# A two-layer decoder trunk on one core: rotary halves swapped by transfers, and the retention's chunk output by full-width matmuls

## The chip, the core and the metric

One Trainium2 chip, and one of its cores. The time is device time in microseconds from the start to the end of an execution. The profile is one execution, taken by the hardware profiler. The engines are PE (TensorE, with PEld for its weight loads), DVE (VectorE), ACT (ScalarE), POOL (GpSimd) and SP (SyncE, which issues most transfers).

## The reference, cut to what matters

The program is a trunk of two layers over 1024 tokens of width 1024, in float32. Each layer mixes tokens in four branches (short convolution, latent attention, spatial gating, retention), merges them by gates, and then mixes channels. Two branches turn their queries and keys by position: the attention the last 32 of each head's 96 channels, the retention all 64. The retention works in chunks of 128 tokens with a state that is carried on.

```python
def rotary(x, positions):
    ...
    x1, x2 = xf[..., :half], xf[..., half:]
    return jnp.concatenate([x1 * cos - x2 * sin, x2 * cos + x1 * sin], axis=-1).astype(x.dtype)

def retention_mixer(q, k, v, g, positions, ret_g):
    ...
    scores = jnp.einsum('bnihd,bnjhd->bnhij', qc, kc) * decay
    o_inner = jnp.einsum('bnhij,bnjhd->bnihd', scores, vc)
    kv_chunk = jnp.einsum('bnjhd,bnjhe->bnhde', kc * k_decay[:, :, None], vc)
    ...
    def step(state, kv_n):
        return state * chunk_decay + kv_n, state
    ...
    o_cross = jnp.einsum('bnihd,bnhde->bnihe', qc * q_decay[:, :, None], prev)
    o = head_layer_norm((o_inner + o_cross).reshape(B, S, H, dk), ret_g).reshape(B, S, MIX_W)
```

## The kernel before

The program is a sequence of phases with a barrier between them: for each layer a front phase, an attention phase, a back phase and a channel mixer. Inside a phase every engine has its own queue, written out by hand, and semaphores tie the queues together. Channels lie on the 128 partitions and tokens along them.

**Half-blocks.** The large products are float32 products made of three passes (L259, L260, L261), with 128 output channels as a block `j`. A block is two halves of 512 tokens, and a half-block is 24 passes of 128x512. Its weights go through a pipeline: SP loads `w_raw`, ACT rounds it into `w_hi`, POOL subtracts into `w_lo`. Small work is written between half-blocks, by a function `beside` on each engine.

**Front phase.** Blocks 4 to 11 carry the attention's four heads, two blocks each, in four steps behind their half-blocks: `up` (the head's query and key from the latents, L460 and L463), `sums` (sums of squares for the norm, L315), the spread of the inverse root (L321), and `rotate` (L477). DVE normalises the head (L792) between steps three and four. `rotate` multiplies the 32 rotary rows by a permutation matrix with signs, so that the two halves of 16 rows change places in PSUM. DVE multiplies this by the sine table into `sined` (L801), POOL has multiplied the unswapped rows by the cosine table (L657), and adds both (L663, the turn). ACT copies and squares the next head (L584 to L592), and its squares wait for the turn of the head before, as they share a buffer.

**Back phase.** 32 gate blocks, each half followed by the product with the branch weights `w_br` (L1314) and by one step `g` of other work. Steps 7 to 10 turn the two query tiles and two key tiles of the retention (`r_turn`, L1205; then L1475 and L1478 on DVE, L1173 on POOL). From step 11 on, each chunk `c` of the retention takes two steps: transposes of keys and values (L1217) together with the output of the chunk before, then key-value product (L1226) and scores (L1236). The output of a chunk (`r_chunk_out`) is made for each of four heads by a product of values and scores (L1249) and, from chunk 1 on, one of state and decayed queries (L1252). Each has a result of 64 rows, so the heads go to the upper or the lower half of the PSUM partitions. A drain of PE follows, whose end tells ACT that the output is there.

Of the kernel before, what the change touches and what calls it, by code (L numbers as in the profile page):

```python
# [31 lines left out]
P = 128  # L32
# [28 lines left out]
(K_ID, K_ONE, K_BLK, K_PRET, K_PMLA, K_NEG, K_TRI, K_LOW) = [P * i for i in range(8)]  # L61
K_DEC = 8 * P
# [8 lines left out]
K_N = K_EPS + 1  # L71


def constants():
# [8 lines left out]
    def swap(first, half, col):  # L83

        for j in range(half):
            c[first + half + j, col + first + j] = -1.0
            c[first + j, col + first + half + j] = 1.0

    swap(0, HD // 2, K_PRET)
    swap(HD, HD // 2, K_PRET)  # L90
    swap(QKN, QKR // 2, K_PMLA)
# [20 lines left out]
    c[:, K_EPS] = EPS  # L112
    return c
# [236 lines left out]
def front_phase(nc, m, a, l):  # L350
# [34 lines left out]
    def flat(t):  # L385
# [5 lines left out]
             "up", "rope_in", "q_in", "q_squared", "q_summed", "q_root", "q_inv", "q_spread", "normed", "q_turned",  # L391
# [3 lines left out]
    with phase(nc, *names) as (block, s):  # L395
# [6 lines left out]
        def _(sp):  # L402
# [5 lines left out]
            def spill(j):  # L408
                sp.wait_ge(s.evicted, ended(j, 1))
                i = j - SPILL0  # L410
                sp.dma_start(a.rows[P * i:P * i + P, :], flat(stage[j % 2])).then_inc(stored[j % 2], 16)

# [35 lines left out]
            for j in range(2, NFRONT):  # L448
                load(j)
                if SPILL0 <= j - 3 < CONV0:  # L450
                    spill(j - 3)
# [4 lines left out]
        def _(pe):  # L456
# [15 lines left out]

            def rotate(n):
                for q in range(2):
                    pe.wait_ge(s.normed, 2 * n + q + 1)
                    for half in range(NHALF):
                        last = pe.matmul(m.ps[RR, 2 + 2 * q + half, :], cst[RR, K_PMLA + QKN:K_PMLA + QK],  # L477
                                         qk[n][RR, q, half * HALF:(half + 1) * HALF], start=True, stop=True)
                    last.then_inc(s.q_turned, 1)

            def beside(j, half):
# [17 lines left out]
                if step == 0:  # L499
# [3 lines left out]
                    else:  # L503
                        pe.wait_ge(s.sined, 2 * n)
# [9 lines left out]
                else:  # L514
                    rotate(n)
# [45 lines left out]
        def _(act):  # L561
# [6 lines left out]
            def sine(t):  # L568
# [3 lines left out]
                act.activation(m.table[:, 2 * (1 - t) + 1, :], red[t][:, :], ACT.Sin).then_inc(s.sines, 1)  # L572
# [75 lines left out]
        def _(pool):  # L648
# [38 lines left out]
        def _(dve):  # L687
# [1904 lines left out]
```

## Time and profile before

| | |
|---|---|
| median of 3 runs | 5506.73 us (5505.9 to 5511.57) |
| the profiled execution, its own time from first to last instruction (the span) | 5506.5 us |
| mean granted TensorE clock | 0.980 |

The span and the median differ by 0.2 us, so nothing of size lies around the span. The profile page gives each engine's busy time over the span. The trace gives single instructions with start and length; rows that follow each other on one line and one tile are merged (x8 is eight instructions), and a bracket at a row's end is the time that the engine was idle ahead of it and who ended that. A float32 product that is not split into three passes shows as two matmul records, so a product of two halves of 512 columns is four records.

### The profile page before, as it was taken

The page shows a single profiled execution, that of the slowest core. Times are in us where ns is not written, and L with a number is a line of the kernel's source. Part 1 is how long each engine was busy: PE and PEld are TensorE (multiplying, and loading weights), DVE is VectorE, ACT ScalarE, POOL GpSimd, SP SyncE. Part 2 cuts the span into 40 slices and gives each one's busy share as a digit, 9 for nine tenths or more (in the row PEclk, how much of TensorE's full clock was granted, in tenths as well). Part 3 has the DMA queues.
Part 4 walks back from the last instruction along what each step waited for, and adds up shares of the span by engine and source line. Part 5 has one row for each costly group of instructions (what it writes and reads, how often), then busy time and mean ns, then how long its engine had stood idle before and what let it go on. Part 6 is the DMA issues. An engine that isn't in the chain of part 4 may idle for free. (4 is left out here: it accounts for less than half of the span.)

```text
span 5506.5 us, 71366 instructions
## 1 busy us (share of the span) xinstructions
PE 5251.4 (95%) x29584; PEld 4415.1 (80%) x29585; DVE 2747.0 (50%) x2536; ACT 1809.8 (33%) x1615; POOL 754.9 (14%) x329
## 2 busy tenths in 40 slices
PE   7999999999999899999995999999999999999995
PEld 5677667778788767766774999989899999998985
DVE  7335247443624632523334545445575457854566
ACT  3113121132222221412123333334463336643354
POOL 1411111134444332021111000000000000000001
PEclk9999999999999999999998999999999999999997
DMA  5211124323635612021125555556695559965578
GB/s 180 80 54 41 42 75 113 124 88 107 196 98 146 187 60 71 16 62 42 48 95 187 189 194 194 189 177 213 206 329 190 192 195 315 360 209 193 188 249 306
DMA packets 810438, 853.72 MB, mean 155 GB/s; under 512 B 19250, under 2 KB 732082, under 8 KB 809906
## 3 DMA queue, kind: packets, MB, share of 16 engines
q1 hardware_dynamic: 802274, 820.18, 45.8%
q0 software_dynamic: 4608, 16.78, 0.8%
q10 hardware_dynamic: 3408, 14.68, 0.8%
q8 instruction: 106, 1.74, 0.1%
q14 instruction: 42, 0.34, 0.0%
HBM read 793.90 MB, written 57.67 MB: 155 GB/s over the span
## 5 line engine op out<-in xcount | busy, mean ns | idle before, releaser
L259 PE MATMUL banks<-h_hi,w_hi 128*128 128x512 f32 x2432 | 994.3, 409 | 55.2 <-DVE h_lo L739 24.7
L259 PE MATMUL banks<-e_x_hi,e_w_hi 128*128 128x256 f32 x3584 | 1015.4, 283 | 9.7 <-DVE e_w_lo L2269 9.7
L260 PE MATMUL banks<-e_x_lo,e_w_hi 128*128 128x256 f32 x3584 | 1014.9, 283 | 0.0
L261 PE MATMUL banks<-e_x_hi,e_w_lo 128*128 128x256 f32 x3584 | 1014.9, 283 | 0.0
L260 PE MATMUL banks<-h_lo,w_hi 128*128 128x512 f32 x2432 | 956.4, 393 | 0.0
L261 PE MATMUL banks<-h_hi,w_lo 128*128 128x512 f32 x2432 | 956.1, 393 | 0.0
L2269 DVE TENSOR_TENSOR e_w_lo<-e_raw,e_w_hi 128x2048 fp32r<-128x2048 f32 x340 | 764.0, 2285 | 190.3 <-ACT e_w_hi L2207 190.3
L2207 ACT ACTIVATE e_w_hi<-e_raw 128x2048 fp32r<-128x2048 f32 x340 | 647.1, 1911 | 498.8 <-PE banks L261 488.1
L259 PEld LDWEIGHTS banks<-e_x_hi,e_w_hi 128*128 128x128 f32 x3584 | 688.9, 192 | 11.1 <-DVE e_w_lo L2269 10.9
L260 PEld LDWEIGHTS banks<-e_x_lo,e_w_hi 128*128 128x128 f32 x3584 | 688.9, 192 | 0.2
L261 PEld LDWEIGHTS banks<-e_x_hi,e_w_lo 128*128 128x128 f32 x3584 | 688.8, 192 | 0.0
L259 PEld LDWEIGHTS banks<-h_hi,w_hi 128*128 128x128 f32 x2432 | 462.2, 190 | 205.9 <-issue 72.5
L260 PEld LDWEIGHTS banks<-h_lo,w_hi 128*128 128x128 f32 x2432 | 463.4, 191 | 103.5 <-issue 13.2
L261 PEld LDWEIGHTS banks<-h_hi,w_lo 128*128 128x128 f32 x2432 | 462.2, 190 | 100.1
L2414 DVE TENSOR_TENSOR e_w_lo<-e_raw,e_w_hi 128x2048 fp32r<-128x2048 f32 x168 | 382.4, 2290 | 252.2 <-ACT e_w_hi L2214 252.1
L2214 ACT ACTIVATE e_w_hi<-e_raw 128x2048 fp32r<-128x2048 f32 x168 | 321.9, 1916 | 372.2 <-PE banks L261 371.3
L259 PE MATMUL banks<-e_w_hi,e_hid_hi 128*128 128x512 f32 x1120 | 436.8, 390 | 0.0
L261 PE MATMUL banks<-e_w_hi,e_hid_lo 128*128 128x512 f32 x1120 | 435.8, 389 | 0.0
L260 PE MATMUL banks<-e_w_lo,e_hid_hi 128*128 128x512 f32 x1120 | 435.8, 389 | 0.0
L2391 DVE TENSOR_TENSOR e_act<-e_act,banks 128x512 f32<-128x512 f32 (+1 forms) x168 | 100.5, 598 | 572.3 <-PE banks L261 572.3
L253 POOL TENSOR_TENSOR w_lo<-w_raw,w_hi 128x1024 fp32r<-128x1024 f32 (+1 forms) x136 | 324.0, 2383 | 448.1 <-ACT w_hi L248 448.1
L2498 POOL DMA_INDIRECT c_ya<-y_scratch,slot x8 | 12.8, 1594 | 2499.5 <-issue 2473.2
(311 smaller groups left out, 7153.8 us busy)
## 6 DMA issues: line engine op xcount, KB each, us to landing
e_raw<-in_moe_w_dram SPq DMA_DIRECT2D x510, 1024.0 KB, 5.9
w_raw<-in_ffn_w_dram SPq DMA_DIRECT2D x120, 512.0 KB, 3.9
w_raw<-in_w_in_dram SPq DMA_DIRECT2D x108, 512.0 KB, 4.0
f_ada_raw<-in_ada_w_dram SPq DMA_DIRECT2D x48, 512.0 KB, 4.9
g_ada_raw<-in_ada_w_dram SPq DMA_DIRECT2D x32, 512.0 KB, 4.1
e_io<-row_scratch SPq DMA_DIRECT2D x13, 1024.0 KB, 7.5
x_scratch<-x_res SPq DMA_DIRECT2D x24, 512.0 KB, 2.7
row_scratch<-stage SPq DMA_DIRECT2D x24, 512.0 KB, 2.6
```

The lines of the kernel that those rows point to most:

```text
L253: pool.tensor_tensor(m.w_lo[b][:, 0:kt, :], m.w_raw[b][:, 0:kt, :], m.w_hi[b][:, 0:kt, :].bitcast(F32), ALU.subtract).then_inc(s.lo_ready, 1)
L259: pe.matmul(out, wh, rh, start=first, stop=False)
L260: pe.matmul(out, wh, rl, start=False, stop=False)
L261: return pe.matmul(out, wl, rh, start=False, stop=last)
L2207: act.activation(flat(w_hi[u]), flat(raw[n % RING]), ACT.Copy).then_inc(s.hi_ready, 1)
L2214: act.activation(flat(w_hi[c % 4]), flat(raw[n % RING]), ACT.Copy).then_inc(s.hi_ready, 1)
L2269: eng.tensor_tensor(flat(w_lo[u]), flat(raw[n % RING]), flat(w_hi[u]).bitcast(F32), ALU.subtract).then_inc(lo_sem[u], 1)
L2391: dve.tensor_tensor(act_t[h][:, 0:width], act_t[h][:, 0:width], m.ps[:, 2 + h, 0:width], ALU.mult).then_inc(s.hid, 1)
L2414: dve.tensor_tensor(flat(w_lo[c % 4]), flat(raw[n % RING]), flat(w_hi[c % 4]).bitcast(F32), ALU.subtract).then_inc(s.lo2, 1)
L2498: pool.indirect_dma_start(dst[:, :], None, a.y_rows[0:SLOTS, :], bass.IndirectOffsetOnAxis(ap=m.slot[:, t, q:q + 1].bitcast(U32), axis=0)) ...
```

## The change

Three things change. In the front phase, SP swaps the two halves of 16 rows of each normalised head by two transfers from `qk` into `sined`, and DVE multiplies `sined` by the sine table in place. In the back phase, the retention's query and key tiles are loaded a second time from the scratch rows in DRAM, in pieces of 32 rows with the halves exchanged, into `r_sine`, which DVE multiplies in place. The signs that stood in the permutation matrices are applied to the sine tables once, as a scale of ACT's sine. The third: the tile of values gets a block of 64 zero columns between the two heads of a pair, and the state becomes a 128x128 tile with two blocks of 64x64 on its diagonal. So one product with 128 rows covers two heads, the heads' results add up in PSUM, and the drain is gone. The key-value product becomes two products of 128x128. The state's update is four operations of 64 rows in place of two of 128, and four fills with zeros are added per layer.

```diff
+K_SMLA = K_EPS + 1
+K_SRET = K_SMLA + 1
+K_N = K_SRET + 1
...
+    c[:, K_SMLA] = np.where(i % QKR < QKR // 2, -1.0, 1.0)
+    c[:, K_SRET] = np.where(i % HD < HD // 2, -1.0, 1.0)
...
+            def swap_halves(n):
+                sp.wait_ge(s.normed, 2 * n + 2)
+                if n:
+                    sp.wait_ge(s.done, n)
+                mid = QKN + QKR // 2
+                sp.dma_start(sined[QKN:mid, :, :], qk[n][mid:QK, :, :]).then_inc(s.swapped, 16)
+                sp.dma_start(sined[mid:QK, :, :], qk[n][QKN:mid, :, :]).then_inc(s.swapped, 16)
 
...
+                n = (j - HEAD0 - 4) // 2
+                if (j - HEAD0) % 2 == 0 and 0 <= n < NG:
+                    swap_halves(n)
...
-            def rotate(n):
-                for q in range(2):
-                    pe.wait_ge(s.normed, 2 * n + q + 1)
-                    for half in range(NHALF):
-                        last = pe.matmul(m.ps[RR, 2 + 2 * q + half, :], cst[RR, K_PMLA + QKN:K_PMLA + QK],
-                                         qk[n][RR, q, half * HALF:(half + 1) * HALF], start=True, stop=True)
-                    last.then_inc(s.q_turned, 1)
 
...
-                        pe.wait_ge(s.sined, 2 * n)
+                        pe.wait_ge(s.normed, 2 * n)
...
-                else:
-                    rotate(n)
...
-                pool.wait_ge(s.q_turned, 2 * n + 2)
...
+                dve.wait_ge(s.swapped, 32 * (n + 1))
                 for q in range(2):
-                    dve.wait_ge(s.q_turned, 2 * n + q + 1)
-                    if n and q == 0:
-                        dve.wait_ge(s.done, n)
-                    dve.tensor_tensor(sined[RR, q, :], flat(m.ps[RR, 2 + 2 * q:4 + 2 * q, :]), m.table[RR, 3, :], ALU.mult).then_inc(s.sined, 1)
+                    dve.tensor_tensor(sined[RR, q, :], sined[RR, q, :], m.table[RR, 3, :], ALU.mult).then_inc(s.sined, 1)
...
-    vt = [m.place(f"rt_vt{l}{b}", [P, MIX], F32, R + (94 + b) * KB) for b in range(2)]
+    vt = [m.place(f"rt_vt{l}{b}", [P, 2, 3, HD], F32, R + at * KB) for b, at in enumerate((94, 142))]
...
-    state = [m.place(f"rt_state{l}{b}", [P, 2, HD], F32, R + 140 * KB + 512 * b) for b in range(2)]
+    state = [m.place(f"rt_state{l}{b}", [P, 2, P], F32, R + (140 + b) * KB) for b in range(2)]
...
+            def swapped_load(t):
+                if t < 2:
+                    sp.wait_ge(s.y2, 2)
+                else:
+                    sp.wait_ge(s.rotated, t - 1)
+                for o in range(0, P, HD // 2):
+                    at = P * (4 + t) + (o ^ (HD // 2))
+                    sp.dma_start(r_sine[t % 2][o:o + HD // 2, :], a.rows[at:at + HD // 2, :]).then_inc((s.swap0, s.swap1)[t % 2], 16)
...
+                    for t in range(2):
+                        swapped_load(t)
...
+                if j == 6:
+                    for t in range(2, 4):
+                        swapped_load(t)
...
-                        pool.wait_ge(s.r_turned, t + 1)
+                        pool.wait_ge((s.q_in, s.k_in)[t // 2], 32)
...
-            def r_turn(t):
-                pe.wait_ge((s.q_in, s.k_in)[t // 2], 32)
-                if t >= 2:
-                    pe.wait_ge(s.sined, t - 1)
-                else:
-                    pe.wait_ge(s.biased, t + 1)
-                for half in range(NHALF):
-                    last = pe.matmul(m.ps[:, 4 + 2 * (t % 2) + half, :], cst[:, K_PRET:K_PRET + P], turns[t][:, toks[half]], start=True, stop=True)
-                last.then_inc(s.r_turned, 1)
...
-                for h in range(NG):
-                    rows = slice(HD * (h % 2), HD * (h % 2) + HD)
-                    cols = slice(HD * h, HD * h + HD)
-                    last = pe.matmul(m.ps[rows, 4, HD * (h // 2):HD * (h // 2) + HD], kd[c % 2][:, cols], vt[c % 2][:, cols],
-                                     start=True, stop=True)
+                for t in range(2):
+                    last = pe.matmul(m.ps[:, 4, P * t:P * t + P].rearrange("p (b n) -> p b n", b=2), kd[c % 2][:, P * t:P * t + P],
+                                     vt[c % 2][:, t, 0:3:2, :], start=True, stop=True)
...
-                for h in range(NG):
-                    rows = slice(HD * (h % 2), HD * (h % 2) + HD)
-                    dst = m.ps[rows, 5, P * (h // 2):P * (h // 2) + P]
-                    pe.matmul(dst, vt[c % 2][:, HD * h:HD * h + HD], pr[c % 2][:, h % 2, P * (h // 2):P * (h // 2) + P],
-                              start=True, stop=(c == 0), skip_group_check=True)
+                else:
+                    pe.wait_ge(s.padded, 3)
+                for t in range(2):
+                    dst = m.ps[:, 5, P * t:P * t + P]
+                    for b in range(2):
+                        last = pe.matmul(dst, vt[c % 2][:, t, b:b + 2, :].rearrange("p b n -> p (b n)"), pr[c % 2][:, b, P * t:P * t + P],
+                                         start=(b == 0), stop=(b == 1 and c == 0))
                     if c:
-                        pe.matmul(dst, state[c % 2][rows, h // 2, :], qd[c % 2][rows, h // 2, :], start=False, stop=True,
-                                  skip_group_check=True)
-                pe.drain().then_inc(s.o, 1)
+                        last = pe.matmul(dst, state[c % 2][:, t, :], qd[c % 2][:, t, :], start=False, stop=True)
+                last.then_inc(s.o, 1)
...
-                        act.activation(vt[c % 2][:, :], m.ps[:, 6, 0:MIX], ACT.Copy).then_inc(s.v_in, 1)
+                        act.activation(vt[c % 2][:, :, 0:3:2, :], m.ps[:, 6, 0:MIX].rearrange("p (t b n) -> p t b n", t=2, b=2),
+                                       ACT.Copy).then_inc(s.v_in, 1)
...
-                dve.wait_ge(s.r_turned, t + 1)
-                if t == 0:
-                    dve.wait_ge(s.y2, 2)
-                if t >= 2:
-                    dve.wait_ge(s.rotated, t - 1)
-                dve.tensor_tensor(r_sine[t % 2][:, :], pair(t % 2), m.table[:, 1, :], ALU.mult).then_inc(s.sined, 1)
+                dve.wait_ge((s.swap0, s.swap1)[t % 2], 64 * (t // 2) + 64)
+                dve.tensor_tensor(r_sine[t % 2][:, :], r_sine[t % 2][:, :], m.table[:, 1, :], ALU.mult).then_inc(s.sined, 1)
...
+                    dve.memset(state[1][:, :, :], 0.0).then_inc(s.padded, 1)
+                    dve.wait_ge(s.rotated, 4)
+                    for b in range(2):
+                        dve.memset(vt[b][:, :, 1, :], 0.0).then_inc(s.padded, 1)
...
-                        dve.scalar_tensor_tensor(out=state[(c + 1) % 2][:, t, :], in0=state[c % 2][:, t, :], scalar=cst[:, K_CD + t:K_CD + t + 1],
-                                                 in1=m.ps[:, 4, HD * t:HD * t + HD], op0=ALU.mult, op1=ALU.add).then_inc(s.state, 1)
+                        for b in range(2):
+                            rows, cols = slice(HD * b, HD * b + HD), slice(HD * b, HD * b + HD)
+                            dve.scalar_tensor_tensor(out=state[(c + 1) % 2][rows, t, cols], in0=state[c % 2][rows, t, cols],
+                                                     scalar=cst[rows, K_CD + t:K_CD + t + 1],
+                                                     in1=m.ps[rows, 4, P * t + HD * b:P * t + HD * b + HD],
+                                                     op0=ALU.mult, op1=ALU.add).then_inc(s.state, 1)
...
```

On PE, in the back phase, around the output of chunk 1 (`rt_p` are the decayed scores, `rt_vt` the values, `rt_qd` the decayed queries); before, where the last two rows stand twice more ahead of the next L259:

```order
L1314 MATMUL banks<-ys,w_br_3419 128x512 x2
L1217 MATMUL banks<-const,r_k_3435 128x128 x2
L1217 MATMUL banks<-const,r_v_3436 128x128 x2
L1249 MATMUL banks<-rt_p_3441,rt_vt_3445 64x128
L1252 MATMUL banks<-rt_qd_3447,rt_state_3449 64x128
L1249 MATMUL banks<-rt_p_3441,rt_vt_3445 64x128
L1252 MATMUL banks<-rt_qd_3447,rt_state_3449 64x128
```

and with the change, up to the next half-block:

```order
L1309 MATMUL banks<-ys,w_br_3399 128x512 x2
L1215 MATMUL banks<-const,r_k_3415 128x128 x2
L1215 MATMUL banks<-const,r_v_3416 128x128 x2
L1247 MATMUL banks<-rt_p_3421,rt_vt_3425 128x128 x2
L1250 MATMUL banks<-rt_qd_3427,rt_state_3429 128x128
L1247 MATMUL banks<-rt_p_3421,rt_vt_3425 128x128 x2
L1250 MATMUL banks<-rt_qd_3427,rt_state_3429 128x128
L254 MATMUL banks<-h_hi,w_hi_56 128x512
```

Eight products of 64 rows in two alternating shapes became six of 128 rows in one shape; the transposes ahead and the half-block behind stay where they were.

On SP, in the front phase, around the loads for block 8 and 9 with the change; before, the rows of `sined` were not there and the others stood in the same order:

```order
L401 DMA w_raw_54<-in_w_in_dram 128x8x128
L413 DMA sined_101<-qk_106 16x2048
L414 DMA sined_101<-qk_106 16x2048
L406 DMA row_scratch<-stage_99 128x1024
L401 DMA w_raw_55<-in_w_in_dram 128x8x128
L406 DMA row_scratch<-stage_98 128x1024
```

The two swaps of the first head come behind the load of block 8 and ahead of the store of block 5; they wait for the head's norm, and the rows behind them with them.

On SP, in the back phase, at the loads for blocks 5 to 7 (`w_br` is the branch weights' tile, `r_k` and `r_v` the retention's keys and values), before:

```order
L1118 DMA w_raw_55<-in_w_in_dram 128x8x128
L1122 DMA w_br_3419<-in_w_branch_dram 128x2x128
L1099 DMA r_k_3435<-row_scratch 128x1024 x2
L1099 DMA r_v_3436<-row_scratch 128x1024 x2
L1118 DMA w_raw_54<-in_w_in_dram 128x8x128
L1122 DMA w_br_3418<-in_w_branch_dram 128x2x128
L1118 DMA w_raw_55<-in_w_in_dram 128x8x128
```

and with the change:

```order
L1121 DMA w_raw_55<-in_w_in_dram 128x8x128
L1125 DMA w_br_3399<-in_w_branch_dram 128x2x128
L1093 DMA r_k_3415<-row_scratch 128x1024 x2
L1102 DMA r_sine_3418<-row_scratch 32x1024 x4
L1102 DMA r_sine_3419<-row_scratch 32x1024 x4
L1093 DMA r_v_3416<-row_scratch 128x1024 x2
L1121 DMA w_raw_54<-in_w_in_dram 128x8x128
L1125 DMA w_br_3398<-in_w_branch_dram 128x2x128
L1102 DMA r_sine_3418<-row_scratch 32x1024 x4
L1102 DMA r_sine_3419<-row_scratch 32x1024 x4
L1121 DMA w_raw_55<-in_w_in_dram 128x8x128
```

The first eight pieces stand between the keys and the values, the other eight behind the branch weights of block 6 and ahead of the weight load of block 7. The first eight wait for the gating branch to be done, as its buffer is reused; the others for the first two rotations.

## Rows read from the trace of the kernel before

**Rows 1.** The page's first part: busy time, share and instructions of each engine.

```profile
PE 5251.4 (95%) x29584; PEld 4415.1 (80%) x29585; DVE 2747.0 (50%) x2536; ACT 1809.8 (33%) x1615; POOL 754.9 (14%) x329
```

**Rows 2.** Front and back stage: length, busy us of PE, PEld, DVE, ACT, POOL; PE clock.

```profile
120.00:280.00 160.00, 160.00 (x615) 102.89 (x614) 53.58 (x49) 32.33 (x34) 59.82 (x21) 0.96 0.24 76
580.00:760.00 180.00, 178.11 (x820) 122.98 (x819) 39.40 (x76) 31.43 (x49) 23.89 (x10) 1.00 0.16 43
```

**Rows 3.** Timeline of PE, first head's rotation: start, length, engine, line, tiles.

```profile
146.59 3.62 PE L477 MATMUL banks<-qk,const 32*32 32x512 f32 x8
150.13 0.50 PE L259 MATMUL banks<-h_hi,w_hi 128*128 128x512 f32 x1
```

**Rows 4.** Table by stretch, PE alone: a rotation and the half-block behind it.

```profile
146.59:157.31 10.72, 10.72 (x33) 0.84 0.32 99
216.88:226.02 9.14, 9.14 (x34) 1.00 0.36 115
250.47:262.76 12.29, 12.29 (x33) 0.72 0.28 85
```

**Rows 5.** The same, behind a rotation and between two rotations.

```profile
255.00:259.00 4.00, 4.00 (x10) 0.50 0.52 131
157.31:181.76 24.45, 24.45 (x101) 1.00 0.14 44
```

**Rows 6.** Timeline of PE: two passes 24 apart, nothing else between.

```profile
300.18 0.39 PE L259 MATMUL banks<-h_hi,w_hi 128*128 128x512 f32 x1
...
305.62 0.39 PE L259 MATMUL banks<-h_hi,w_hi 128*128 128x512 f32 x1
```

**Rows 7.** Timeline of PE: branch products behind steps 6, 7 and 8's half-blocks.

```profile
535.14 1.88 PE L1314 MATMUL banks<-ys,w_br 128*128 128x512 f32 x4
...
542.35 1.88 PE L1314 MATMUL banks<-ys,w_br 128*128 128x512 f32 x4
...
551.24 1.88 PE L1314 MATMUL banks<-ys,w_br 128*128 128x512 f32 x4
```

**Rows 8.** Timeline of PE: output of chunk 0, output of chunk 1, next half-block.

```profile
596.19 0.66 PE L1249 MATMUL banks<-rt_p,rt_vt 128*64 128x128 f32 x8
...
613.30 0.43 PE L1249 MATMUL banks<-rt_p,rt_vt 128*64 128x128 f32 x2
...
616.49 0.47 PE L259 MATMUL banks<-h_hi,w_hi 128*128 128x512 f32 x1 [0.23 <-issue]
```

**Rows 9.** Timeline of PE in the attention of layer 1: sixteen passes, next product.

```profile
2217.04 1.95 PE L958 MATMUL banks<-prob_t,v_ones 128*128 128x128 f32 x16
2218.82 0.81 PE L932 MATMUL banks<-qk 96*128 96x384 f32 x2
```

**Rows 10.** Timeline of PE: key-value product of chunk 0.

```profile
587.34 0.45 PE L1226 MATMUL banks<-rt_vt,rt_kd 128*64 128x64 f32 x8
```

**Rows 11.** Transfers: count, KB each, median us from issue to landing.

```profile
w_br<-in_w_branch_dram SPq DMA_DIRECT2D x64, 128.0 KB, 2.3
r_v<-row_scratch SPq DMA_DIRECT2D x4, 512.0 KB, 6.6
```

**Rows 12.** Timeline of DVE, POOL, ACT and PE: first head's end, second head's squares.

```profile
141.06 2.47 DVE L792 SCALAR_TENSOR_TENSOR qk<-qk,small,banks 96x1024 f32<-96x1024 f32 x2 [0.41 <-PE banks L321]
151.63 4.99 POOL L663 TENSOR_TENSOR qk<-qk_sq,sined 32x2048 f32<-32x2048 f32 x1 [1.33 <-DVE sined L801]
164.63 1.05 ACT L589 ACTIVATE qk_sq<-qk 96x1024 f32<-96x1024 f32 x1
168.36 1.06 PE L315 MATMUL banks<-qk_sq,const 96*32 96x512 f32 x8
```

**Rows 13.** Timeline of SP: issue of the branch weights of block 6.

```profile
562.03 0.38 SPq L1122 DMA_DIRECT2D w_br<-in_w_branch_dram  x1
```

**Rows 14.** L1478's instructions (ns, min/median/max); timeline of DVE: a chunk's state.

```profile
L1478 DVE TENSOR_TENSOR r_q<-r_q,r_sine x4: 1225/2281/3337, 548.5 to 2376.4; 128x1024 f32<-128x1024 f32 x4
588.13 0.47 DVE L1496 SCALAR_TENSOR_TENSOR rt_state<-rt_state,const,banks 128x64 f32<-128x64 f32 x2
```

More of the change, by code:

```diff
@@ L58 @@
 C_SU, C_SV, C_RQ, C_RK, C_RV, C_RG, C_GATE = 1184, 1440, 1696, 1952, 2208, 2464, 2720
-(K_ID, K_ONE, K_BLK, K_PRET, K_PMLA, K_NEG, K_TRI, K_LOW) = [P * i for i in range(8)]
-K_DEC = 8 * P
+(K_ID, K_ONE, K_BLK, K_NEG, K_TRI, K_LOW) = [P * i for i in range(6)]
+K_DEC = 6 * P
 K_KDEC = K_DEC + NG * P
@@ L70 @@
 K_EPS = K_EXP + NE
-K_N = K_EPS + 1
+K_SMLA = K_EPS + 1
+K_SRET = K_SMLA + 1
+K_N = K_SRET + 1
 def constants():
@@ L81, in constants @@
     c[:, K_BLK:K_BLK + P] = i[:, None] // HD == i[None, :] // HD
[L83 to L91, printed above, removed]
     c[:, K_NEG:K_NEG + P] = np.where(i[None, :] > i[:, None], -BIG, 0.0)
@@ L390, in front_phase @@
              "l_squared", "l_summed", "l_root", "l_inv", "l_spread", "l_done",
-             "up", "rope_in", "q_in", "q_squared", "q_summed", "q_root", "q_inv", "q_spread", "normed", "q_turned",
+             "up", "rope_in", "q_in", "q_squared", "q_summed", "q_root", "q_inv", "q_spread", "normed", "swapped",
              "cosed", "sined", "done", "acc"]
@@ L571, in sine @@
                 act.wait_ge(s.reduced, 2 * t + 1)
-                act.activation(m.table[:, 2 * (1 - t) + 1, :], red[t][:, :], ACT.Sin).then_inc(s.sines, 1)
+                sign = (K_SMLA, K_SRET)[t]
+                act.activation(m.table[:, 2 * (1 - t) + 1, :], red[t][:, :], ACT.Sin, scale=cst[:, sign:sign + 1]).then_inc(s.sines, 1)
                 act.wait_ge(s.reduced, 2 * t + 2)
@@ L1090, in back_phase @@
                "gelu", "g_squared", "g_summed", "g_root", "g_inv", "g_normed", "g_turned", "vt_in", "mixed", "biased", "y2",
-               "q_in", "k_in", "v_load", "g_in", "r_turned", "cosed", "sined", "rotated", "kv_turned", "kd_in", "v_in", "kv", "state", "qd",
+               "q_in", "k_in", "v_load", "g_in", "swap0", "swap1", "cosed", "sined", "rotated", "kv_turned", "kd_in", "v_in", "padded", "kv", "state", "qd",
                "scored", "decayed", "o", "o_in", "mean", "centred", "r_squared", "r_summed", "r_root", "r_inv", "r_scaled", "silu", "y3",
@@ L1212, in r_chunk_in @@
                 else:
-                    pe.wait_ge(s.state, 2 * c + 1)
+                    pe.wait_ge(s.state, 4 * c + 1)
                     pe.wait_ge(s.decayed, c)
@@ L1273, in beside @@
                     g_mixed(g - 4)
-                elif TURN0 <= g < TURN0 + 4:
-                    r_turn(g - TURN0)
                 elif CHUNK0 <= g <= CHUNK0 + 2 * ST:
@@ L1491, in r_scores @@
                     dve.wait_ge(s.kv, c + 1)
-                    dve.wait_ge(s.state, 2 * c + 1)
+                    dve.wait_ge(s.state, 4 * c + 1)
                     if c:
                         dve.wait_ge(s.o, c)
+                    else:
+                        dve.wait_ge(s.padded, 3)
                     for t in range(2):
-                        dve.scalar_tensor_tensor(out=state[(c + 1) % 2][:, t, :], in0=state[c % 2][:, t, :], scalar=cst[:, K_CD + t:K_CD + t + 1],
-                                                 in1=m.ps[:, 4, HD * t:HD * t + HD], op0=ALU.mult, op1=ALU.add).then_inc(s.state, 1)
+                        for b in range(2):
[4 more added lines that the diff above has]
+                                                     op0=ALU.mult, op1=ALU.add).then_inc(s.state, 1)
                 if c >= 2:
```

2 lines of the change are left out of this document (1 added, 1 removed).

## The prediction

> **What bounds the kernel now.** The page comes first: TensorE is busy for 95% of the span, the next engine for half of it [rows 1]. An average over stages decides nothing, so the table by stretch comes second. In the front stage (the stretch with the query and key heads) and in the back stage (the one with the retention) TensorE is busy for 160.00 of 160.00 us and 178.11 of 180.00 us, while VectorE, ScalarE and GpSimd are busy for 37% of it at most [rows 2]. So whatever leaves TensorE's queue in these two stages comes off the time, as long as nothing that replaces it makes TensorE wait. The third view, TensorE's timeline, says what leaves.
>
> **The head rotation.** The reader should see the end of one head in [rows 3]: eight passes of 32x32 hold TensorE from 146.59 to 150.13, 3.54 us, though they turn only 32 rows. The cost does not end there. A half-block of 24 matmuls follows, and the window from the rotation's start to that half-block's end is 10.72 us at a mean granted clock of 0.84 for this head; two more heads give 10.67 and 10.70, one gives 12.29 at 0.72, and the other four 9.14, 9.14, 9.14 and 9.12 at 1.00 [rows 4]. In the slow ones the clock right behind the rotation is 0.50, the lower of the two levels (1.2 GHz against 2.4); in the long stretch between two rotations, with this stage's other small matmuls in it, it is 1.00 [rows 5]. What the engine did before each fall was the rotation. A half-block behind another half-block takes 305.62 - 300.18 = 5.44 us [rows 6]. Without the rotation each of the eight windows should be that half-block: 80.92 - 8 x 5.44 = **37.4 us** saved. Of this 8 x (9.14 - 5.44) = 29.6 is the rotation at full clock and 7.8 what the slow clock costs. The lower bound keeps the falls (29.6). I take 37.4, since between the heads' rotations the clock never falls.
>
> **The retention rotation.** Half a block without it takes 542.35 - 535.14 = 7.21 us, with it 551.24 - 542.35 = 8.89 [rows 7]. Four of these in each of two layers: 8 x 1.68 = **13.4 us**.
>
> **The chunk output.** From the first pass of chunk 1's output to the next half-block is 616.49 - 613.30 = 3.19 us, for 16 half-width passes in two alternating shapes and a drain, behind which the engine idles 0.23 us more [rows 8]. After the change it is 12 passes of 128x128 with 128 columns, one shape, no drain. The trace has that very shape in the attention: 16 passes from 2217.04 to 2218.82, 0.111 us each [rows 9]. So 12 x 0.111 = 1.34 us, a gain of 1.85 on each of 7 chunks in 2 layers: **25.9 us**. The upper bound of the new cost is today's pace, 3.19 / 16 = 0.2 each, so 2.39 us and a gain of 0.80 (11.2 in all). The lower bound is chunk 0's pace, eight passes in 0.66 us [rows 8], so 12 x 0.083 = 1.0 and a gain of 2.19 (30.7). I take the attention's row, the same shape. Chunk 0 swaps 8 narrow passes for 8 full ones: 0.66 us and a drain's 0.23 against 8 x 0.111 = 0.89, nothing. The key-value product trades eight narrow passes in 0.45 us [rows 10] for four at 0.111, also nothing.
>
> Here a rule stands against the change. The Trainium skill, "TensorEngine Tiling (Array Packing)", Theoretical Speedup, says that a dimension of 64 or less can gain up to twice by splitting the array, and this edit pads such matmuls back to full width, half of it zeros. By that rule 16 half-width passes are worth eight full ones, 0.89 us, the new ones cost 0.45 more, and the term is +6.2 us in place of -25.9. The row is far from that: 3.19 us. The same page of the Trainium skill, Key Properties, says that changing the split drains the engine, and these passes change it every time.
>
> **What takes their place, and why I cost it at nothing.** *Head swap.* Two transfers of 128 KB per head, on SP's queue. No row shows such a short one inside the on-chip memory; the nearest are 2.3 us (128 KB) and 6.6 us (512 KB each, in a burst) [rows 11]. SP can issue once the head is normalised, 141.06 + 2.47 = 143.53 [rows 12], some 3 us before TensorE reached the rotation, so even 3 us of landing brings VectorE's product no later than today. How late may it be? The next head's squares wait for GpSimd's turn. ScalarE's first square starts at 164.63, two take 2.1 us, and TensorE wants both at 168.36 [rows 12]: on the old time scale the turn may end at 168.36 - 2.1 = 166.3, and at 161.0 with TensorE 5.3 us earlier (10.72 - 5.44). Back from there, the turn of 4.99 and two sine products of 1.23 leave 153.5; less 143.5 and two issues of 0.4, **9.2 us** for the landing. Behind SP's waiting swap stand a store of the same block, which waits for a still later eviction, and the next weight load, which waits for a later GpSimd rest. They lose nothing.
>
> *Retention swap.* Eight transfers of 128 KB for the first pair of tiles, eight more for the second. The second pair is the tight one: SP reaches it behind the branch weights of the seventh block [rows 13], when TensorE ends that half-block's product, and the first chunk needs all four rotations two half-blocks later, 2 x 7.21 = 14.4 us. Nine issues at 0.4 take 3.6, the product and the sum 2.5; 8.3 us are left for a landing that takes 6.6 at worst. The weight load queued behind the eight issues is needed a block later.
>
> *VectorE against GpSimd.* The sine products now read both operands from the on-chip memory. The one kind of row that does so runs in 1.23 us or, beside a GpSimd operation, in up to 3.34 [rows 14]. Doubly hit, a head's two products take 4.2 us more, inside the 9.2 less 3 of landing; in the retention the last pair could be (4.2 + 6.6) - 8.3 = 2.5 us late in each layer, so 5 us as the outer bound, and I take 0. *State.* Four operations for two, 0.47 us more [rows 14], with half a block until the next chunk asks.
>
> **Sum.** 37.4 + 13.4 + 25.9 = 76.7. The profiled execution's span is 5506.5, the median of the runs 5506.73, so span and median can be used alike: 5506.7 - 76.7 = **5430.0 us**. Other engines have the room [rows 2].
>
> **Rivals.**
> 1. *The clock falls stay*, because something else in the head provokes them. For: only four of eight rotations were followed by one. Against: none happens between the rotations. 5430.0 + 7.8 = 5437.8. Chance 0.12.
> 2. *The wide passes run at today's pace*, because their weights change each time. For: a new stationary tile for every pair of passes, as now. Against: so it is in the attention row. 5430.0 + 14.7 = 5444.7. Chance 0.09.
> 3. *Narrow passes are cheap and something else fills the 3.19 us*, which stays. For: chunk 0's eight ran side by side, 0.083 each, so that 16 of them (1.32) equal 12 wide ones (1.34). Against: chunk 0 waits for the same things and has nothing of the kind in its 0.66. The term is 0: 5455.9. The Trainium skill's rule above makes it 5462. Chance 0.03.
> 4. *The swaps land late.* Past 9.2 us each further us holds back the squares, and so TensorE, in the six heads that have a successor. At 9.2 + 76.7 / 6 = 22 us the gain is gone, beyond that the kernel is **slower**; at 25 us it is 5430.0 + 6 x 15.8 = 5525. For: both transfers of a head touch only 16 rows. Against: four times the bytes land in 6.6 us in a burst. Chance 0.03 (0.02 more that it ends level).
> 5. *The last pair of the retention is late* by the outer bound: 5435. Chance 0.08.
>
> **Numbers.** My forecast has 0.63 and its own range is 5423 (chunk 0's pace, and about 2 us of shape changes that I did not count) to 5436. The range for 8 in 10 takes in rivals 1, 2 and 5, and nearly what 1 and 2 give together (5452): **5422 to 5450**. The bound of a measurable change is 0.2%, 11 us: faster 0.95, level 0.02, slower 0.03.
>
> **What would show it.** Right: the half-blocks behind where rotations stood at 5.4 to 5.7 us with a clock of 1.00 in all eight heads; retention half-blocks at about 7.2; 12 passes in about 1.35 us and no idle behind them; VectorE's sine product starting within 4 us of the head's normalisation. Wrong: TensorE idle ahead of the sums of squares (rival 4) or of the first chunk's transposes (rival 5), a clock of 0.50 in the front stage with no rotation (1), passes 0.2 us apart (2, 3).

## The result, and the profile after

The changed kernel took 5493.0 us (median of 5 runs, 5488.2 to 5496.18), the kernel before 5508.59 us beside it (5505.9 to 5511.57). The ratio is 0.9961, with a 95% interval of 0.9951 to 0.9972: 21 us faster by the ratio (the two medians lie 15.6 us apart), where 77 were forecast. The profiled execution has a span of 5486.3 us, 20.2 less than before.

Every term of the sum is in the new trace. The first fence is TensorE's table by stretch (length, busy us, granted clock, share of the DMA engines, GB/s): the two half-blocks between which the first and the second head's rotation stood, and a stretch in which the clock had been 0.50 [rows 5].

```profile
140.90:151.91 11.01, 11.01 (x52) 1.00 0.79 292
170.70:181.72 11.02, 11.02 (x53) 1.00 0.38 97
255.00:259.00 4.00, 4.00 (x20) 1.00 0.00 0
```

Two half-blocks run straight through in 11.0 us, 5.5 each, at full clock; what [rows 4] showed behind the rotations is gone. The next fence is TensorE's timeline: the two branch products between which the first retention tile had been turned (before at 542.35 and 551.24 [rows 7]), then the output of chunk 1, which answers to [rows 8], and the half-block behind it.

```profile
523.62 1.88 PE L1309 MATMUL banks<-ys,w_br 128*128 128x512 f32 x4
...
530.82 1.88 PE L1309 MATMUL banks<-ys,w_br 128*128 128x512 f32 x4
...
587.75 0.61 PE L1247 MATMUL banks<-rt_p,rt_vt 128*128 128x128 f32 x4
588.20 0.39 PE L1250 MATMUL banks<-rt_qd,rt_state 128*128 128x128 f32 x2
588.42 0.61 PE L1247 MATMUL banks<-rt_p,rt_vt 128*128 128x128 f32 x4
588.87 0.39 PE L1250 MATMUL banks<-rt_qd,rt_state 128*128 128x128 f32 x2
589.01 0.48 PE L254 MATMUL banks<-h_hi,w_hi 128*128 128x512 f32 x1
```

The half-block takes 530.82 - 523.62 = 7.20 us in place of 8.89. The twelve passes take 589.01 - 587.75 = 1.26 us in place of 3.19, and no idle time stands behind them.

Laying the start of the same TensorE instruction in both traces side by side shows how the lead grows:

| up to | before | after | lead | gained in between |
|---|---|---|---|---|
| attention of layer 0 | 368.4 | 346.9 | 21.5 | 21.5, four heads |
| first branch product of the back stage | 482.7 | 463.9 | 18.8 | -2.7 |
| first transposes of chunk 0 | 579.6 | 554.1 | 25.5 | 6.7, four retention tiles |
| step after the last chunk | 739.2 | 700.2 | 39.0 | 13.5, chunk outputs |
| first head of layer 1 | 1943.7 | 1900.8 | 42.9 | 3.9 |
| attention of layer 1 | 2184.8 | 2125.5 | 59.3 | 16.4, four heads |
| first transposes of chunk 0 | 2398.7 | 2332.6 | 66.1 | 6.8, four retention tiles |
| step after the last chunk | 2558.3 | 2478.7 | 79.6 | 13.5, chunk outputs |
| first transposes of the experts | 2983.9 | 2907.2 | 76.7 | -2.9 |
| last transposes of the experts | 5391.2 | 5372.5 | 18.7 | **-58.0** |
| end | 5506.5 | 5486.3 | 20.2 | 1.5 |

At the start of layer 1's expert phase the lead is 76.7 us, the sum of the prediction. (Profiled executions reach this point up to 11 us apart: 2983.9 us in the kernel before, 2987.9 and 2994.7 in experiments 9 and 10, which differ from it by 5 and 10 small products in an idle stretch. So nothing is read from the -2.7, 3.9 and -2.9 between the changed stages, and the equality to a tenth is chance.) Inside that phase, which the change does not touch, 58 us are lost.

**Where in the phase.** TensorE loops there over items of up to 256 tokens. Full items (more than 128 tokens) and narrow ones have code of their own, the narrow items' first in the loop. Each consists of a loop over the up projections, transposes of the next item, and the down projections. From the transposes of one item to those of the next is a lap. These are the starts of two successive laps, before and after:

```profile
3398.15 1.97 PE L2281 MATMUL banks<-const,e_io 128*128 128x128 f32 x16 [0.78 <-DVE e_act L2391]
3638.36 1.96 PE L2281 MATMUL banks<-const,e_io 128*128 128x128 f32 x16 [0.78 <-DVE e_act L2391]
```

```profile
3333.12 1.96 PE L2283 MATMUL banks<-const,e_io 128*128 128x128 f32 x16 [0.78 <-DVE e_act L2393]
3585.60 1.97 PE L2283 MATMUL banks<-const,e_io 128*128 128x128 f32 x16 [0.78 <-DVE e_act L2393]
```

240.2 us became 252.5. All twelve laps, in us:

| | laps |
|---|---|
| before | 174.0, **240.2, 240.2, 240.2**, 165.6, 204.0, **240.2**, 165.6, 127.5, 204.0, **240.2**, 165.6 |
| after | 174.8, **251.2, 252.5, 252.6**, 165.6, 203.9, **251.0**, 165.6, 127.5, 204.0, **251.0**, 165.6 |

Five laps grew, by 10.8 to 12.4 us, 57.3 in all, and they are those in which a full item follows a full item. The rest stayed to 0.1 us, but for 0.8 in the first. TensorE's timeline at such a change of items, after: the last product of one item, the first two of the next, the last before a second stop, and the next.

```profile
3159.71 0.39 PE L256 MATMUL banks<-e_w_hi,e_hid_lo 128*128 128x512 f32 x1
3166.30 0.58 PE L254 MATMUL banks<-e_x_hi,e_w_hi 128*128 128x256 f32 x1 [6.21 <-issue]
3166.68 0.41 PE L255 MATMUL banks<-e_x_lo,e_w_hi 128*128 128x256 f32 x1
...
3170.95 0.41 PE L254 MATMUL banks<-e_x_hi,e_w_hi 128*128 128x256 f32 x1
3173.45 0.39 PE L255 MATMUL banks<-e_x_lo,e_w_hi 128*128 128x256 f32 x1 [2.09 <-issue]
```

TensorE waits 6.21 us at the jump and 2.09 us 22 products later, both for "issue", that is for nothing the profile shows: no semaphore, no data. The table by stretch adds the clock (length; busy us of PE, PEld, DVE, ACT, POOL; PE clock):

```profile
3166.30:3173.45 7.15, 5.06 (x22) 4.77 (x23) 4.49 (x2) 2.02 (x2) 0.00 (x0) 0.62 1.04 327
3173.45:3183.45 10.00, 10.00 (x83) 10.00 (x84) 0.79 (x2) 4.51 (x4) 0.00 (x0) 1.00 0.44 141
```

In the middle of the first of these stretches, for PE alone:

```profile
3167.00:3170.50 3.50, 3.50 (x18) 0.50 1.01 295
```

The 22 products behind the wait took 5.06 us, and 22 of the next stretch take 22 x 10.00 / 83 = 2.65. So the lap's 11 us are 8.3 of waiting and 2.4 of slow clock behind it. Before, at the same place, the next item's first product starts 0.23 us behind the start of the last one, which is the usual pace:

```profile
3235.71 0.39 PE L261 MATMUL banks<-e_w_hi,e_hid_lo 128*128 128x512 f32 x1
3235.94 0.28 PE L259 MATMUL banks<-e_x_hi,e_w_hi 128*128 128x256 f32 x1
```

What moved in that time is in the third part of the page, the DMA queues (packets, MB, share). Before and after, the queues that carry instructions:

```profile
q8 instruction: 106, 1.74, 0.1%
q14 instruction: 42, 0.34, 0.0%
```

```profile
q8 instruction: 171, 2.80, 0.2%
q14 instruction: 43, 0.35, 0.0%
```

The program as compiled has 27298 instructions for TensorE before and 26860 after. 1.74 MB in 106 packets, spread over 27298 instructions, is 64 bytes each and 16.4 KB or 256 instructions a packet: before, TensorE's program was read once. After, 65 packets more are moved. Here is queue q8 after the change, in the whole lap from 3081.94 to 3333.12, in its first wait (3160.00 to 3166.30) and in its second (3171.00 to 3173.45):

```profile
q8 instruction: 9, 0.15, 0.3%
q8 instruction: 2, 0.03, 2.6%
q8 instruction: 1, 0.02, 2.6%
```

In the trace these three packets run from 3160.09 to 3161.75, from 3163.26 to 3164.26 and from 3171.12 to 3172.15; TensorE goes on at 3166.30 and 3173.45. So the waits for "issue" are times in which the engine's instructions are on their way. Between 3500 us and the end the kernel before moved none. After, each of the five longer laps moves nine; the others from the fifth on move 1 to 6, and are no longer than before. In "Runtime: NRT & Kernel Launch", Instruction fetch mechanics, the Trainium skill says that TensorE's instruction memory holds 2048 instructions, refilled in blocks of 256, and that a branch whose target lies outside the current window of two pages waits for its transfer. The packets of 16.4 KB agree with the block's size; a window of two pages does not agree with the kernel before, whose loop has jumps ahead and back in every lap and which moved no packet from 3500 us on.

**Theory: code position.** The item loop is 1733 instructions long in both kernels, 6.8 blocks. The change takes 438 instructions out ahead of it (a float32 product that is not split is four, others two), so it starts elsewhere in its first block: 30 instructions behind the block's start before, 104 after. (I take the edge of a block from the second wait, 44 instructions behind the full items' first product; edges are good to a few instructions.) It straddles 7 blocks before and 8 after, and in the second case it no longer stays in the memory. **Rivals:** the other engines' new code or transfers slow the laps; or the clock does, having another history.

### The profile page after: what moved, and what is told of

Its sections match the earlier page's. It is cut to its first block and busy times, and to the rows that moved or that the text cites. A ratio compares the mean times of both kernels' runs of the same rounds, so it can differ in the third digit from the quotient of the medians.

```text
span 5486.3 us, 70996 instructions
## 1 busy us (share of the span) xinstructions
PE 5193.1 (95%) x29376; PEld 4413.3 (80%) x29377; DVE 2769.5 (50%) x2570; ACT 1811.3 (33%) x1615; POOL 760.3 (14%) x329
## 5 line engine op out<-in xcount | busy, mean ns | idle before, releaser
L255 PE MATMUL banks<-e_x_lo,e_w_hi 128*128 128x256 f32 x3584 | 1023.0, 285 | 10.5 <-issue 10.5
```

What stands on the lines that cost most here:

```text
L255: pe.matmul(out, wh, rl, start=False, stop=False)
```

## Experiments

Each was timed in 3 or 5 rounds beside the kernel before, whose medians there were 5512.9 (first four), 5514.3 (next four) and 5514.7 us (last three). Most expectations count from 5508 us, which is 5 to 7 us below these, so a gain or a loss is best read from the ratio. In absolute time experiments 1, 2, 9 and 11 ended above their ranges, by 0.6, 4.5, 2.1 and 3.2 us. Products that are added have no reader.

**1. The changed kernel with the loop moved back.**

```diff
+            for _ in range(45):
+                pe.matmul(m.ps[:, 7, 0:64], m.const[:, K_ID:K_ID + P], m.const[:, K_ONE:K_ONE + 64], start=True, stop=True)
             turn(1, None)
             n_items = field(pe, 0, 3, MAX_ITEMS)
```

> The changed kernel with 45 small products written ahead of the expert phase's first transposes on TensorE, where it waits 38.6 us for a transfer; nobody reads their result. They are 180 more instructions in TensorE's program, so the loop over the experts' items starts 180 instructions later. Theory (code position): the loop's 1733 instructions come in blocks of 256; in the kernel before they lay in 7 blocks and stayed in the engine's instruction store, in the changed kernel they lie in 8 and are fetched again on each lap. 180 instructions later they lie in 7 again. Then a lap of two full items takes 240.2 us as before in place of 251.0 to 252.6, no instruction packets move after the first lap, and the time is 5493 - 57 = 5436 us (5428 to 5442). Rival (the laps are slower because of the other engines' new code or the transfers in that phase): laps stay at 251 to 253, time 5493. Rival (clock history: fewer small products ahead of the phase): the same, 5493.

Measured: 5442.6 us, ratio 0.987 (0.9856 to 0.9885). The five laps are 240.2 again, and the page shows

```profile
q8 instruction: 105, 1.72, 0.1%
```

The products took 19.4 us and held the phase's start up until 2916.6, 9.4 us late, hence 5443 and not 5436. Adding work to the changed kernel made it 50 us faster.

**2. The kernel before with the loop moved away**, by `range(19)` at the same place.

> The kernel before, with nothing of the change, and 19 such products at the same place: 76 more instructions for TensorE, so that the loop lies as against the blocks as it does in the changed kernel (2 instructions off). Theory (code position): laps of two full items rise from 240.2 to about 251 to 253 us, some 65 instruction packets more, the time rises by 57 to about 5565 us (5555 to 5572). Both rivals: nothing of the change is in it and the products lie in a wait of 38.9 us, so the time stays at 5508 (within 4 us).

Measured: 5576.5 us, ratio 1.0117 (1.0102 to 1.0131). The five laps are 252.8, 251.0, 252.6, 253.3 and 253.9, and q8 moves 173 packets. Nothing of the change is in this kernel, so the first rival falls, and the loss goes with where the loop lies. The second, the clock, is not out by this run alone, as the 19 products are work for TensorE ahead of the phase. It goes with experiments 9 and 10, where 5 such products change nothing and 10 cost the laps.

**3. The head swap alone**: the diff's parts in the front phase, with both permutation matrices kept and the sign for the heads' sine only.

> Only the head swap by transfers; retention and chunk output as before. 128 instructions fewer for TensorE, by which the loop lies in 8 blocks. Theory (code position): the two front stages give their 37.9 us, the five laps of two full items take about 57 back, so the kernel is slower than before, about 5528 us (5515 to 5535). Rivals: the gain of the front stays, 5471 us, or a part of the 57 us comes with it if the loss belongs to the swaps' transfers, between 5471 and 5500.

Measured: 5474.4 us, ratio 0.9927 (0.9915 to 0.994). This expectation missed by 54 us. The laps are 240.2 but for 241.6 and 241.7 in the two that come first behind narrow items; q8 moves 126 packets. So 8 straddled blocks need not cost much, and the theory in its first form is wrong.

**4. The chunk output alone**: the values' tile and the state with zeros, their products, update and fills.

> Only the chunk output by full products (with the key-value products, the values' tile and the state that go with it); both rotations by products as before. 238 instructions fewer for TensorE, by which the loop lies in 7 blocks again. Theory (code position): laps of 240.2 us, and the whole gain of the two retentions, 27.0 us, arrives at the end: 5508 - 27 = 5481 us (5476 to 5487). Rival (other engines' new code, or fewer products ahead of the phase): laps are slower in part, 5481 to 5538.

Measured: 5502.5 us, ratio 0.9982 (0.9973 to 0.9992), 21 us above what was expected; against the 5512.9 beside it the gain is 10 us in place of 27. TensorE's queue is as before, but the other one is not:

```profile
q8 instruction: 105, 1.72, 0.1%
q14 instruction: 99, 0.81, 0.0%
```

and VectorE has a line among its waits that the kernel before does not have (us in total, times, longest):

```profile
DVE e_act L2405 <- issue: 45.4, 6, 8.4
```

The laps in which a narrow item begins are 2.4 to 3.9 us longer (168.0, 169.5, 130.1, 169.5), the five of full items 0.5 to 0.7, 15.7 in all. The waiting engine is now VectorE, whose program grew by 34 instructions ahead of its own loop of 295.

**The theory's second form.** What counts is not how many blocks the loop straddles, but how many different blocks the instructions of one lap lie in, the blocks that it touches. A full item's lap enters at the loop's top, jumps 614 instructions ahead over the narrow items' code and runs to the loop's end, and I count the block behind that, too, as fetched ahead. If a loop starts at 0 to 59 in its block, that makes 8 blocks; from 60 on its end lies in one more, 9; from 154 on the jump lands a block later and skips one whole, 8 again. So 8 stay and 9 do not. Experiments 5 to 11 were made to test this.

**5 and 6. The changed kernel, with the products in an idle stretch**: 45 or 20 of them behind the last product of the routing phase, where TensorE waits 33 us for the next phase.

```diff
             pe.matmul(m.ps[:, 4, ST * NE:2 * ST * NE], cst[:, K_LOW:K_LOW + P], both2, start=True, stop=True).then_inc(s.ranked, 1)
+            for _ in range(45):
+                pe.matmul(m.ps[:, 7, 0:64], cst[:, K_ID:K_ID + P], cst[:, K_ONE:K_ONE + 64], start=True, stop=True)
```

> The changed kernel with the 45 small products moved one phase ahead, behind TensorE's last product of the routing phase, where it then idles for 33 us, so that they hold nothing up (in the first run with them they ended 9.4 us after the transfer that they were to be hidden behind). Theory (code position): laps of 240.2 us, no instruction packets after the first lap, and the span 5440.0 - 9.4 = 5431 us (5425 to 5438). Rival (a shift of the code helps only if it lies right ahead of the loop, or the gain came from TensorE being busy ahead of it): laps of 251 to 253 again, 5486.

> The same with 20 products in place of 45, 80 instructions more than in the changed kernel. The loop then straddles 8 blocks, as it did there. First form of the theory (more than 7 blocks straddled means fetching on every lap): laps of 251 to 253, 5486 us. Second form (what counts is how many different blocks one lap touches, with the one fetched ahead: the lap of a full item jumps over the code for narrow items, and here that jump of 614 instructions skips a whole block, as in the kernel with the head swap alone): laps of 240 to 242, a few packets only where narrow and full items alternate, 5431 to 5437 us.

Measured: 5430.2 us with 45 (ratio 0.9849, 0.9836 to 0.9862) and 5433.8 us with 20 (0.9856, 0.9842 to 0.987). With 45 all five laps are 240.2; with 20 they are 240.2 three times, 241.9 and 241.6, and 125 packets move. The second form holds, and both kernels beat the two that were given.

**7. The chunk output alone, VectorE's loop moved.**

```diff
+            for _ in range(40):
+                dve.sem_inc(s.pad, 1)
             x_rest(1)
```

> The chunk output alone, with 40 semaphore instructions for VectorE ahead of the expert phase's loop, where it waits 34 us. In the run without them VectorE idled 45 us with no releaser in that phase, while a second instruction queue moved 99 packets in place of 42. Theory (code position, on VectorE): its loop of 295 instructions then lies in 3 blocks of 128 in place of 4, that queue is back at 42 or 43 packets, VectorE's idle time without a releaser is gone, laps are 240.2, 165.6 and 127.4 us again, and the whole gain of 27.0 us arrives: 5508 - 27 = 5481 us (5476 to 5487). Rival (the lost 16 us belong to something else in the chunk output's code): stays at 5498.

Measured: 5483.0 us, ratio 0.9944 (0.9932 to 0.9957). The laps are those of the kernel before to 0.1 us, the wait for issue is gone, and the page shows

```profile
q8 instruction: 105, 1.72, 0.1%
q14 instruction: 42, 0.34, 0.0%
```

So the 16 us that experiment 4 lost were VectorE's instructions. 40 instructions more, and the kernel is 20 us faster.

**8. Both swaps, chunk output as before.**

> Both swaps by transfers, with the chunk output as before: 200 instructions fewer for TensorE, by which one lap of a full item touches 9 blocks, as in the changed kernel. Theory (code position, second form): the two stages give 37.9 + 13.5 = 51.4 us, the five laps of two full items take 57 back: 5508 - 51 + 57 = 5514 us (5505 to 5522), so no gain at all. Rival (the loss comes with the chunk output's code): 5457 us.

Measured: 5507.1 us, ratio 0.9991 (0.9982 to 1.0). The lead at the first transposes is 2983.9 - 2930.9 = 53 us; the five laps are 249.7 to 250.7, 49.7 us in all, and it is gone again. An edit that takes 51 us out of its stages shows next to nothing in the end.

**9 and 10. The edge**, in the kernel before: `range(5)` and `range(10)` in the routing phase's idle stretch.

> The kernel before with 5 small products in the idle stretch of the routing phase, 20 instructions more for TensorE. The loop then ends some 10 instructions ahead of the eighth block's start. Theory (code position): laps of 240.2 us, no packets after the first lap, no change of time: 5508 us (within 5). Rival (each added product ahead of the loop costs something): a little slower.

> The same with 10 products, 40 instructions more, 20 more than the run before it. The loop then ends some 10 instructions behind the eighth block's start, and a lap of a full item touches 9 blocks. Theory (code position): laps of 250 to 254 us and 57 us more, 5565 us (5555 to 5575), all of it from 20 instructions. Rival (the loss grows with the shift, and not at an edge): between 5508 and 5530.

Measured: 5515.1 us (ratio 1.0003, 0.9994 to 1.0013) with 5 and 5561.4 us (1.0088, 1.0071 to 1.0105) with 10. The five laps are 240.2 with 5 and 249.0 to 249.4 with 10; q8 moves 106 and 173 packets. (The laps with 10 products end a little below the 250 to 254 expected.) Twenty instructions in a stretch where the engine idles anyway decide over 46 us.

**11. The retention swap alone.**

> Only the retention's swap by transfers: 72 instructions fewer for TensorE. The loop straddles 8 blocks, but the jump over the narrow items' code skips one, as in the run with the head swap alone. Theory (code position, second form): the two retentions give 13.5 us, the two laps in which narrow and full items alternate take 1 to 2 us each: 5508 - 13.5 + 3 = 5497 us (5490 to 5502). First form: 8 blocks straddled, 5508 - 13.5 + 57 = 5552 us.

Measured: 5505.2 us, ratio 0.9983 (0.9974 to 0.9993), 9.5 us below the kernel before beside it where 10.5 were expected. The laps are 240.2 three times, 242.0 and 241.9, 126 packets: second form, not first.

TensorE's part of it in one table (the start of the loop in its block, blocks straddled, blocks a full item's lap touches):

| kernel | start | straddled | touched | full laps, us | q8 packets |
|---|---|---|---|---|---|
| before | 30 | 7 | 8 | 240.2 | 106 |
| 1, 5: after, 45 products | 28 | 7 | 8 | 240.2 | 105 |
| 4, 7: chunk output alone | 48 | 7 | 8 | 240.7 to 240.9, 240.2 | 105 |
| 9: before, 5 products | 50 | 7 | 8 | 240.2 | 106 |
| 10: before, 10 products | 70 | 8 | 9 | 249.0 to 249.4 | 173 |
| 8: both swaps | 86 | 8 | 9 | 249.7 to 250.7 | 172 |
| after | 104 | 8 | 9 | 251.0 to 252.6 | 171 |
| 2: before, 19 products | 106 | 8 | 9 | 251.0 to 253.9 | 173 |
| 3: head swap alone | 158 | 8 | 8 | 240.2 to 241.7 | 126 |
| 6: after, 20 products | 184 | 8 | 8 | 240.2 to 241.9 | 125 |
| 11: retention swap alone | 214 | 8 | 8 | 240.2 to 242.0 | 126 |

The five laps lose 45.0 us in experiment 10, 49.7 in 8, 57.3 in the changed kernel and 62.7 in 2, so the loss is not the same wherever 9 blocks are touched. The wait at the jump is in all of them, 6.2 to 7.0 us; of second waits over 1 us experiment 10 has none in these laps, 8 has three, and the other two have five each.

## Why the prediction was wrong, step by step

- **What bounds the kernel**, that what leaves TensorE's queue in these two stages comes off the time: right for the stages. It was then taken for the whole kernel.
- **Head rotation, 37.4 us:** right. 21.5 + 16.4 = 37.9, and the clock falls went with the rotations. Rival 1 is out.
- **Retention rotation, 13.4 us:** right. 6.7 + 6.8 = 13.5.
- **Chunk output, 25.9 us:** right, 27.0. The passes run at 1.26 / 12 = 0.105 us, not at today's 0.2 (rivals 2 and 3). The rule of the Trainium skill that was weighed against this edit ("TensorEngine Tiling (Array Packing)", Theoretical Speedup) would have made it +6.2 us; the trace, with 1.26 us for the wide form and 3.19 for the split one, does not agree for these passes. The start of chunk 1's output before, and the half-block behind chunk 0's:

```profile
613.30 0.43 PE L1249 MATMUL banks<-rt_p,rt_vt 128*64 128x128 f32 x2
613.66 0.43 PE L1252 MATMUL banks<-rt_qd,rt_state 64*64 64x128 f32 x2
614.02 0.43 PE L1249 MATMUL banks<-rt_p,rt_vt 128*64 128x128 f32 x2
...
597.09 0.47 PE L259 MATMUL banks<-h_hi,w_hi 128*128 128x512 f32 x1 [0.24 <-issue]
```

A product of two passes starts every 0.36 us, 0.18 a pass, where chunk 0's passes in one shape took 0.083 [rows 8] with the same idle time behind their drain. So most of the 3.19 us is the pace of the products and not the drain; whether the alternation makes that pace or the second shape does by itself, no run shows.
- **Swaps landing:** in time, within the 9.2 and 8.3 us that were allowed for them. The page's list of transfers (count, KB each, median us to landing), and VectorE's timeline in the first head, normalisation and sine products:

```profile
r_sine<-row_scratch SPq DMA_DIRECT2D x32, 128.0 KB, 4.7
...
sined<-qk SPq DMA_DIRECT2D x16, 128.0 KB, 3.4
```

```profile
141.04 2.47 DVE L788 SCALAR_TENSOR_TENSOR qk<-qk,small,banks 96x1024 f32<-96x1024 f32 x2 [0.41 <-PE banks L316]
...
149.45 3.10 DVE L795 TENSOR_TENSOR sined<-sined,rope_tables 32x1024 f32<-32x1024 f32 x2 [2.08 <-DMA sined<-qk]
```

One mark was missed: the sine products start 149.45 - 143.51 = 5.9 us behind the normalisation in this head and 4.2 to 4.3 in layer 0's other three, not within 4 (in layer 1 it is 4.0). TensorE did not wait for them. Rivals 4 and 5 are out.
- **The sum, 5506.7 - 76.7:** here it failed. The 76.7 were there at 2907 us. But the subtraction takes every phase that the diff leaves alone to keep its time, and "other engines have the room" was all that was asked of them. Each product taken out was counted as time and never as instructions of a program. 438 instructions fewer moved the experts' loop to a place where a lap of a full item touches nine blocks, and only eight stay. In the five laps in which a full item follows a full one, nine packets were fetched again, at 11.5 us a lap: 57.3 us back, a term that the prediction put at nothing without asking. None of the five rivals has this, so no chance was held for it, and the range ends 38 us short of the lowest run.

With the loop moved back by 180 instructions the changed kernel takes 5430.2 us (experiment 5), where 5430.0 was forecast. That the two numbers meet is chance: the kernel before ran at 5514.3 us beside it, 7.6 above the time that the sum starts from, so the gain is 84 us (76 to 90 by the interval) against 76.7, and 5506.5 - 5432.6 = 73.9 between the profiled executions. Within that spread it is the test of the terms; the prediction for the kernel as it was given stays wrong. Experiments 2, 9 and 10 show the cause without the change, 1, 5 and 6 remove it with the change.

What stays open: that the block behind the loop's end is fetched ahead is inferred from the count of 8 and 9. The nine packets of a lap agree with it, but do not show which block each one is, nor which gives way. The starts in the table are compiled counts set against one wait, good to a few instructions; the runs themselves place the first edge between 50 and 70 and the second between 106 and 158. The wait at the jump holds two packets, of 1.7 and 1.0 us, with 1.5 us between them and 2.0 behind; why it has these gaps was not taken apart. The weight loads keep the DMA engines busy at that time (a share of 1.04 from 3166 to 3173). VectorE's edge lies somewhere in the 12 instructions by which its loop starts later in experiment 4 than in the changed kernel, which so escaped it narrowly; no run lies between.

## What to carry to other kernels

An edit ahead of a long loop has a second effect that no stage shows: it moves the loop's code, so compare the packets of the instruction queues, and the laps of every loop that the diff leaves alone, before judging the edit by its total. Queues whose bytes exceed the program's size are fetching something twice; a wait for "issue" in which their packets run says where that costs time, as some laps here moved packets again and lost nothing. A loop near the size of the instruction memory wants its place checked after each edit (or fewer instructions), and a few instructions in an idle stretch are enough to move it.

## What the runs showed of the hardware

- TensorE's instructions came in packets of 1.74 MB / 106 = 16.4 KB. By the count of the table, full items' laps that touch 8 such blocks stayed at 240.2 us, or within 2 us of it where item kinds alternate or VectorE waited, and laps that touch 9 took 249 to 254 and moved nine packets each. 8 x 256 instructions agree with the 2048 that the Trainium skill gives ("Runtime: NRT & Kernel Launch", Instruction fetch mechanics).
- The second instruction queue moved 0.81 MB in 99 packets, 8.2 KB each, in experiment 4, while VectorE waited for issue. The same section speaks of blocks of 16 KiB for every engine; for this queue the measurement is half of that.
- A fetch at a jump held TensorE 6.2 to 7.0 us, and the clock fell to 0.50 behind it: 22 products in 5.06 us in place of 2.65.
